# Coefficients sent straight to the partner's place, look-ups masked four tiles at a time, and all of U3 ahead of V0

**Profile.** How to read it: one execution, slowest core, us unless ns; L and a number is a source line. 1 busy time by engine, 2 the same in 40 slices (tenths; PEclk the granted TensorE clock), 3 DMA queues, 4 the chain that set the end, 5 groups by cost and what they waited for, 6 DMA issues and landing times. The chain is left out here.

```text
span 737.2 us, 6679 instructions; the slowest of 8 cores (729.1 to 737.2 us)
## 1 busy us (share of the span) xinstructions
PE 499.1 (68%) x2604; PEld 221.4 (30%) x2604; DVE 372.7 (51%) x854; ACT 65.2 (9%) x139; POOL 200.6 (27%) x135
## 2 busy tenths in 40 slices
PE   3899998998666766597913035043668579799974
PEld 0122333333111212255602034030444255543211
DVE  0500497411000100249789999999989757640002
ACT  0000012542000010011010001000100000100000
POOL 0000000000000000005383455668855823135400
PEclk9899999999999999897856565566879889999998
DMA  8999999999999999999999999999999999869994
GB/s 241 339 343 337 346 337 338 343 341 340 337 344 343 339 345 339 342 339 342 341 329 342 343 338 337 321 332 339 345 335 341 325 342 343 294 210 325 347 340 156
DMA packets 35221, 241.43 MB, mean 328 GB/s; under 512 B 5186, under 2 KB 5442, under 8 KB 5990
## 3 DMA queue, kind: packets, MB, share of 16 engines
q0 software_dynamic: 18432, 124.92, 49.8%
q1 hardware_dynamic: 16758, 116.09, 46.4%
HBM read 249.78 MB, written 0.52 MB: 340 GB/s over the span
## 5 line engine op out<-in xcount | busy, mean ns | idle before, releaser
L381 POOL DMA_INDIRECT ring<-exp_u,expert x64 | 111.8, 1746 | 288.0 <-DVE expert L1186 209.9
L752 PE MATMUL sc<-ring,spread 128*64 128x512 f32 x512 | 124.0, 633 | 41.7 <-DMA ring<-exp_v,expert_v 41.7
L1305 DVE SCALAR_TENSOR_TENSOR ring<-ring,x 128x2048 f32<-128x2048 f32 x64 | 143.2, 2289 | 11.4 <-DMA ring<-exp_u,expert 11.2
L385 POOL DMA_INDIRECT ring<-exp_v,expert_v x64 | 87.3, 1365 | 83.3 <-PE sc L752 69.5
L415 PE MATMUL z<-ring,xT 128*64 128x512 f32 x384 | 90.6, 602 | 19.9 <-DMA ring<-weights 19.8
L752 PEld LDWEIGHTS sc<-ring,spread 128*64 128x64 f32 x512 | 35.9, 143 | 120.9 <-issue 61.4
L668 PE MATMUL sc<-claims,hot_a 128*128 128x128 f32 x128 | 21.7, 349 | 53.8 <-DVE claims L1203 53.8
L712 PE MATMUL yps<-claims,hot_a 128*128 128x128 f32 x128 | 24.2, 376 | 33.9 <-DVE claims L1203 33.9
L415 PEld LDWEIGHTS z<-ring,xT 128*64 128x64 f32 x384 | 24.4, 136 | 72.3 <-issue 36.9
L415 PE MATMUL z<-ring,mT 128*64 128x512 f32 x128 | 31.0, 604 | 16.2 <-DMA ring<-weights 15.4
L1109 DVE BATCH_NORM_STATS2 bank_stat<-sc 128x6 f32<-128x512 f32 x2 | 1.4, 700 | 72.7 <-PE sc L752 72.6
(11 more groups left out here) (247 smaller groups left out, 528.2 us busy)
## 6 DMA issues: line engine op xcount, KB each, us to landing
ring<-weights SPq DMA_DIRECT2D x108, 1024.0 KB, 33.6
xT<-x_t SPq DMA_DIRECT2D x1, 1152.0 KB, 11.7
ring<-exp_u,expert POOLq DMA_INDIRECT x64, 24.9
ring<-exp_v,expert_v POOLq DMA_INDIRECT x64, 24.7
out<-y SPq DMA_DIRECT2D x2, 256.0 KB, 2.1
xT<-x_t SPq DMA_DIRECT2D x1, 384.0 KB, 3.7
par<-params SPq DMA_DIRECT2D x1, 272.0 KB, 14.3
con<-consts SPq DMA_DIRECT2D x1, 172.0 KB
```

The costliest lines, as they stand in the source:

```text
L381: pool.indirect_dma_start(ring[n % RING][:, :], None, exp_u, bass.IndirectOffsetOnAxis(ap=expert[:, unit, k:k + 1], axis=0)).then_inc(gath ...
L385: pool.indirect_dma_start(ring[n % RING][:, :], None, exp_v, bass.IndirectOffsetOnAxis(ap=expert_v[:, unit, k:k + 1], axis=0), bounds_chec ...
L752: m = pe.matmul(sc[T * e:T * e + T, b, :], spread[:, unit, k, :], w[:, c:c + B], start=False, stop=last)
L1305: dve.scalar_tensor_tensor(out=row, in0=row, scalar=1.0, in1=x2[:].rearrange("p c f -> p (c f)"), op0=ALU.mult, op1=ALU.mult, accum_out=hi ...
```

**Starting point.**

| | before |
|---|---|
| median of 3 runs | 737.99 us |
| the profiled execution | 738.98 us |
| its span, slowest core | 737.2 us |
| spans of the 8 cores | 729.1 to 737.2 us |
| TensorE busy | 499.1 us (68%) |
| VectorE busy | 372.7 us (51%) |
| GpSimd busy | 200.6 us (27%) |
| moved by DMA | 241.43 MB, mean 328 GB/s |

**Computes.**

```python
D_MODEL, SEQ, PEER_HEADS, N_KEYS, TOPK = 2048, 512, 8, 128, 16
def _peer_chunk(xc, w_peer_q, sub_keys_1, sub_keys_2, expert_u, expert_v):
    ...
    v1, i1 = lax.top_k(s1, TOPK)
    v2, i2 = lax.top_k(s2, TOPK)
    cand = (v1[..., :, None] + v2[..., None, :]).reshape(C, PEER_HEADS, TOPK * TOPK)
    cidx = (i1[..., :, None] * N_KEYS + i2[..., None, :]).reshape(C, PEER_HEADS, TOPK * TOPK)
    best, pos = lax.top_k(cand, TOPK)
    eidx = jnp.take_along_axis(cidx, pos, axis=-1).reshape(C, PEER_HEADS * TOPK)
    g = jax.nn.softmax(best, axis=-1).reshape(C, PEER_HEADS * TOPK)
    u = expert_u[eidx]
    h = jnp.einsum('cd,ced->ce', xc, u, preferred_element_type=jnp.float32)
    a = (jax.nn.gelu(h, approximate=False) * g).astype(xc.dtype)
    return jnp.einsum('ce,ced->cd', a, expert_v[eidx])
```

**Patch.**

`TILES` becomes U0 to U3 and then V0 to V3. The guest's coefficient is posted by a one-hot of the host's partition (`place_p`) and of its tile (`place_k`, 0 to 63) into `gates`, [128, 64], where it lies at the host's place, so the second look-up and `weighed_claims` for it are gone. The reading of a look-up is one multiplication of 512 columns on VectorE (`cut`) and four sums on ScalarE (`sum_up`). Picks of unit 0 may now be paired with each other too, and every unit goes through `lay_out`. VectorE's work of a unit lies between the dot products of the next one, and that of unit 3 behind all of them; on TensorE the look-ups of units 0 to 2 are ahead of the V tiles and those of unit 3 between the first few. The diff, cut to its core (declarations of semaphores and some small tiles, and empty lines, are left out):

```diff
@@ -105,10 +105,7 @@
     u = [[("u", unit, k) for k in range(TOPK)] for unit in range(UNITS)]
     v = [[("v", unit, k) for k in range(TOPK)] for unit in range(UNITS)]
-    seq = u[0] + u[1] + u[2]
-    for k in range(TOPK):
-        seq += [u[3][k], v[0][k]]
-    return seq + v[1] + v[2] + v[3]
+    return u[0] + u[1] + u[2] + u[3] + v[0] + v[1] + v[2] + v[3]
...
+        claims_at = at[0]
         claims = fixed("claims", [P, TOPK, NKEY])
         table = fixed("table", [P, NKEY])
-        gates = fixed("gates", [P, NKEY])
+        gates = fixed("gates", [P, UNITS * TOPK])
         half_id = fixed("half_id", [P, UNITS, 2, TOPK])
         expert_v = fixed("expert_v", [P, UNITS, TOPK], U32)
...
         hot_b = fixed("hot_b", [P, TOPK, NKEY], BF16)
+        at[0] = claims_at
+        posts = fixed("posts", [P, TOPK, UNITS * TOPK])
...
@@ -682,35 +679,31 @@
                         m = pe.transpose(tr[:, group % 2, P * q:P * q + P], hot_a[:, 4 * group + q, :], ident)
                     m.then_inc(first_turned, 1)
-            def look_up(unit, again=False):
-                if again:
-                    pe.wait_ge(gates_ready, unit + 1)
-                else:
-                    pe.wait_ge(table_ready, 1)
-                for group in range(4):
-                    n = n_look(unit, group, again)
+            def look_up(unit, lo=0, hi=4):
+                pe.wait_ge(table_ready, 1)
+                for group in range(lo, hi):
+                    n = 4 * unit + group
                     if n < 2:
                         pe.wait_ge(ln_set, 8)
                     else:
                         pe.wait_ge(look_read, n - 1)
-                    if not again:
-                        pe.wait_ge(first_t_ready, 4 * unit + group + 1)
+                    pe.wait_ge(first_t_ready, n + 1)
                     for q in range(4):
-                        m = pe.matmul(z[:, group % 2, P * q:P * q + P], hot_at[:, 4 * group + q, :],
-                                      (gates if again else table)[:, :], start=True, stop=True)
+                        m = pe.matmul(z[:, group % 2, P * q:P * q + P], hot_at[:, 4 * group + q, :], table[:, :],
+                                      start=True, stop=True)
                     m.then_inc(looked, 1)
-            def post_gates(unit):
-                pe.wait_ge(gates_weighed, unit + 1)
+            def post(unit):
+                pe.wait_ge(posts_ready, unit + 1)
                 if unit == 0:
                     pe.wait_ge(keys_read, UNITS - 1)
                 else:
                     pe.wait_ge(gates_ready, unit)
                 for k in range(TOPK):
-                    m = pe.matmul(yps[:, 0:NKEY], hot_a[:, k, :], claims[:, k, :], start=k == 0, stop=k == TOPK - 1)
-                m.then_inc(gated, 1)
+                    m = pe.matmul(yps[:, 0:UNITS * TOPK], hot_a[:, k, :], posts[:, k, :], start=k == 0, stop=k == TOPK - 1)
+                m.then_inc(posted, 1)
             for unit in range(1, UNITS):
                 unit_queries(unit)
@@ -729,14 +722,18 @@
                 claim_experts(unit)
             turn_first(0)
             look_up(0)
-            post_gates(0)
+            post(0)
+            turn_first(1)
+            look_up(1)
+            post(1)
+            turn_first(2)
+            look_up(2)
+            post(2)
             for b in range(2):
                 pe.matmul(sc[:, b, :], alpha_i[:, :], x1[:, b, :], start=True, stop=False)
             beside = {
-                (0, 3): lambda: (turn_first(1), look_up(1)), (0, 6): lambda: post_gates(1), (0, 8): lambda: look_up(1, True),
-                (0, 15): lambda: turn_first(2), (1, 0): lambda: look_up(2), (1, 2): lambda: post_gates(2),
-                (1, 4): lambda: look_up(2, True),
-                (1, 7): lambda: (turn_first(3), look_up(3)), (1, 9): lambda: post_gates(3), (1, 11): lambda: look_up(3, True),
+                (0, 0): lambda: (turn_first(3), look_up(3, 0, 2)), (0, 1): lambda: look_up(3, 2, 3),
+                (0, 2): lambda: look_up(3, 3, 4), (0, 6): lambda: post(3),
             }
             for unit in range(UNITS):
                 for k in range(TOPK):
@@ -889,9 +886,19 @@
                 for group in range(4):
                     act.wait_ge(first_turned, 4 * unit + group + 1)
                     if unit:
-                        act.wait_ge(looked, n_look(unit - 1, group, unit > 1) + 1)
+                        act.wait_ge(looked, 4 * unit - 3 + group)
                     act.activation(hot_at[:, 4 * group:4 * group + 4, :].rearrange("p k s -> p (k s)"), tr[:, group % 2, :],
                                    ACT.Copy).then_inc(first_t_ready, 1)
+            def sum_up(unit):
+                for group in range(4):
+                    act.wait_ge(look_cut, 4 * unit + group + 1)
+                    for q in range(4):
+                        k, c = 4 * group + q, P * q
+                        m = act.activation(z[:, group % 2, c:c + P], z[:, group % 2, c:c + P], ACT.Copy,
+                                           accum_out=found[:, unit % 2, k:k + 1])
+                    m.then_inc(look_read, 1)
             def table_out():
@@ -914,13 +921,11 @@
             unit_exp(3)
             table_out()
             unit_gelu(0)
-            first_out(0)
-            unit_gelu(1)
-            unit_gelu(2)
-            first_out(1)
-            first_out(2)
-            unit_gelu(3)
-            first_out(3)
+            for unit in range(UNITS):
+                first_out(unit)
+                sum_up(unit)
+                if unit + 1 < UNITS:
+                    unit_gelu(unit + 1)
             act.activation(root_warm[:, :], con[:, 0:1], ACT.Sqrt)
             norm_root(2)
@@ -1220,79 +1225,70 @@
                 if unit == 0:
                     dve.wait_ge(claimed, UNITS)
                 else:
-                    dve.wait_ge(first_turned, 4 * unit)
-                    dve.wait_ge(gated, unit)
+                    dve.wait_ge(posted, unit)
                 one_hot(hot_a, unit, 0).then_inc(again_ready, 1)
                 link(one_hot(hot_b, unit, 1))
-            def read_out(unit, dst, again=False):
-                for group in range(4):
-                    n = n_look(unit, group, again)
-                    dve.wait_ge(looked, n + 1)
-                    for q in range(4):
-                        k, c = 4 * group + q, P * q
-                        m = dve.scalar_tensor_tensor(out=z[:, group % 2, c:c + P], in0=z[:, group % 2, c:c + P], scalar=1.0,
-                                                     in1=hot_b[:, k, :], op0=ALU.mult, op1=ALU.mult,
-                                                     accum_out=dst[:, k:k + 1])
-                    m.then_inc(look_read, 1)
-                dve.wait_ge(look_read, n_look(unit, 3, again) + 1)
+            def cut(unit, group):
+                dve.wait_ge(looked, 4 * unit + group + 1)
+                bank = z[:, group % 2, :].rearrange("p (q b) -> p q b", q=4)
+                dve.tensor_tensor(bank, bank, hot_b[:, 4 * group:4 * group + 4, :], ALU.mult).then_inc(look_cut, 1)
             def decide(unit):
-                read_out(unit, found)
-                link(dve.tensor_tensor(other[:, :], found[:, :], names(unit), ALU.subtract))
+                dve.wait_ge(look_read, 4 * unit + 4)
+                link(dve.tensor_tensor(other[:, :], found[:, unit % 2, :], names(unit), ALU.subtract))
                 dve.scalar_tensor_tensor(out=eid[:, :], in0=half_id[:, unit, 0, :], scalar=float(NKEY), in1=half_id[:, unit, 1, :],
                                          op0=ALU.mult, op1=ALU.add)
                 dve.tensor_copy(other_i[:, 0, :], other[:, :])
-                if unit == 0:
-                    dve.tensor_scalar(later[:, :], other[:, :], CLAIM + TOPK * P - 0.5, None, ALU.is_gt)
-                else:
-                    dve.tensor_tensor(later[:, :], other[:, :], names(unit), ALU.is_gt)
+                dve.tensor_tensor(later[:, :], other[:, :], names(unit), ALU.is_gt)
                 link(dve.tensor_scalar(few[:, :], other[:, :], CLAIM + PICKS - 0.5, None, ALU.is_lt))
                 dve.scalar_tensor_tensor(out=paired[:, :], in0=other[:, :], scalar=CLAIM - 0.5, in1=few[:, :],
                                          op0=ALU.is_gt, op1=ALU.mult)
-                dve.tensor_scalar(other_i[:, 1, :], other_i[:, 0, :], T - 1, None, ALU.bitwise_and)
                 link(dve.tensor_tensor(guest[:, :], later[:, :], few[:, :], ALU.mult))
-                dve.tensor_copy(token[:, :], other_i[:, 1, :])
-                dve.tensor_tensor(host[:, :], paired[:, :], guest[:, :], ALU.subtract)
                 dve.scalar_tensor_tensor(out=expert_v[:, unit, :], in0=guest[:, :], scalar=float(ABSENT), in1=eid[:, :],
                                          op0=ALU.mult, op1=ALU.add).then_inc(expert_v_ready, 1)
+                dve.tensor_tensor(host[:, :], paired[:, :], guest[:, :], ALU.subtract)
```

(103 more changed lines are left out.)

**Predicted.** The prediction took transfers at 340 GB/s to bound the kernel, with V slots freed late: 604 us to the first freed slot + 136 of transfers + 12 of issue, latency and ending = 752 us, range 743 to 760.

**After the run.** Change in run time: +4.4%.

The changed kernel takes 770.55 us, the median of 4 runs (769.55 to 771.86), against 738.43 us before: the ratio is 1.0435, 95% interval 1.0411 to 1.0459, so it is 32.1 us slower. The direction was forecast; the time lies 10.6 us above the range.

What follows compares the result with a forecast made beforehand.

Steps and rivals of the forecast that it cites:

- the hole at 640 to 660 us: Kernel before: DMA share 0.59, about 8 us, TensorE's V products waiting for the last unit's second look-up; the change removes it.
- 48 dot products (106 us) and three rounds (59 us): VectorE after weigh(3) at 428.3 us: dot products of 2.2 us, rounds of 19.7 us, no idling, so mark(3) starts at 594.
- the 14 V gathers which fit the ring: V gathers possible before the first V slot is freed at 604 us; they were to be done about 20 us earlier.
- From 604 us 50 V gathers remain: Gathers left once the first V slot is free, each an estimated 0.88 of a full tile, 136 us of transfers.
- TensorE needs 1.94 us per tile and keeps up: V stage from 604 us: TensorE's time per tile is 124.0 / 64, against 3.08 us to transfer a full tile.
- the first wait in TensorE's list: TensorE's first V step contains turn_first(3), which waits for mark(3) behind all of U3; first V slot freed at 604 us.
- the sum: Forecast end time: 604 us to the first freed V slot + 136 of transfers + 12 for issue, latency and ending = 752 us.
- 136 of transfers: From 604 us: 50 V gathers x 0.88 of a full tile x 3.08 us at 340 GB/s.
- 2.5 of issue and latency: Allowance in us, added to the transfers of the remaining V gathers after 604 us.
- the 9.8 us of the sum: Time from the last V tile's landing (727.4 us before the change) to the kernel's end, by the chain of waits.
- The rate of 340 GB/s: Transfer rate over the whole span, taken as the kernel's bound; a full 1.05 MB tile takes 3.08 us.
- The named ways to the other side: Rounds cost VectorE much less, or cores draw more than 340 GB/s once neighbours starve: end at 730 us; faster 0.07.

Runs made afterwards that it cites:

- the run where V tiles ran up to it: Changed kernel with TensorE's post of unit 3 moved from ahead of V0's seventh tile to ahead of V1's seventh: 763.58 us, ratio 1.0326.

**Why the prediction was right in direction and short in size.**

The main cause of the outcome is that gathers stopped for want of a free ring slot. Against the 340 GB/s of a full stage the transfers of the changed kernel lack 45.4 us from 440 to 640 us, those of the kernel before 3.1 us, while all else gave 12 us back (by the slowest core of each profile). Two things hold the slots, VectorE's rounds of pairing among the U tiles and TensorE's side of them ahead of and among the V tiles, once U3 is ahead of V0. With TensorE's work of unit 3 alone moved from among the first V0 tiles to V1, the kernel took 755.5 us instead of 770.6. With VectorE's rounds of units 1 to 3 moved behind U3 (and TensorE's side to match), the stage from 520 to 600 us went from 254 to 334 GB/s and the kernel took 746.1 us. Of two kernels with the new rounds that differ in the order of the tiles alone, and have TensorE's work of units 2 and 3 late, the one with U3 ahead of V0 took 772.5 us, the one in turns 748.3; but in the first VectorE also stood 15.7 us for a look-up behind V tiles that had not landed. How much the order costs by itself is known only roughly: with the old rounds it was some 10 us on six of eight cores, and there too a round among the U tiles held the gathers up, 11.9 us at the longest. The best kernel run with the new rounds is still 7 us slower than the kernel before.

- The forecast that transfers bound the stage and that the hole at 640 to 660 us would go: right. That window moved 200 GB/s before and 317 after. About 2.1 us of transfers went, core by core, where 2 were expected from picks paired inside unit 0. But the forecast put the hole down to the second look-up of the last unit alone. In the kernel before, gathers paused 9.9 us at the post of that unit and 5.4 us at the look-up, and the change keeps the post.
- The forecast that VectorE, with 48 dot products (106 us) and three rounds (59 us), would reach unit 3's round at 594 us, and that TensorE would free no V slot before 604: right to within 2 us, 595.2 and 605.8 us. TensorE stood 10.9 us for that round, ahead of all V tiles. The Trainium skill, "TensorE: Matmul & The Clock Gate", section "The mechanism", says that matmuls start and end strictly in program order; the trace agrees, no V product ran in that wait.
- The forecast that the 14 V gathers which fit the ring would be done about 20 us before 604 us: wrong, without weight for the time. Each takes a slot that a U3 dot product frees, so the last three were issued from 591.6 to 596.4 us.
- The step that failed: "From 604 us 50 V gathers remain" and "TensorE needs 1.94 us per tile and keeps up", so that the transfers would run at full rate from there. They did not. TensorE's seventh V tile stands behind the post of unit 3, whose coefficients VectorE finishes only at 619 us, and from 620.2 to 630.4 us no gather is issued. With this post alone moved sixteen V tiles later the kernel took 763.6 us, so the post is worth 7.0 us, or 9.0 us with each kernel taken against the kernel before timed beside it. The prediction had counted the first wait in TensorE's list and not read the list on.
- In terms of the sum, the first slot came free at 605.8 us, 1.8 us late. From there to the last landing at 759.4 us it took 153.6 us, where the sum had 136 of transfers and 2.5 of issue and latency: 15.1 us more. From the last landing to the end it took the 9.8 us of the sum, and the span is 1.3 us below the measured median. Of the 15.1 us the post is 7 to 9. The other 6 to 8 us are argued from the trace and not tested: the first slots came free one by one, 3 us apart, so that even without the second pause 600 to 640 us moved only 250 GB/s; 640 to 720 us ran at 336 GB/s (0.9 us), and the queue ran thin at the end (312 GB/s from 720 to 759.4 us, 3 us).
- The amount of work was sized rightly: from 606.6 us to the end 46.6 MB were moved by the windows, against 50 x 0.88 x 1.05 = 46 MB in the sum. The rate of 340 GB/s was right by luck: it was read from a line that counts 249.78 MB of HBM reads in both kernels, where the mean of the bytes moved was 328 GB/s before; that full stages ran at 336 and 337 GB/s (520 to 640 us before) shows only in the windows.
- The named ways to the other side did not come: the rounds cost what their rows said, and the transfers ran no faster after the pauses (336 GB/s from 640 to 720 us).
- What the sum did not need but the page shows: transfers were short already before 520 us (303 against 332 GB/s), as the first full round lies among the U tiles. The prediction took them to be lost only at the end.

**What to carry to other kernels.**

Where one ring feeds two consumers, write down for each consumer in its program order every wait that stands between two releases, to the end of the list, not to the first one found; each can stop the loads although the engine is fast enough on average. Work that is needed only later should lie behind the uses that free slots: TensorE's side of the last round moved eighteen tiles later gave 15 us. Three rounds put in a row behind U3 opened a new hole (251 GB/s from 600 to 640 us); whether spreading them out would close it was not run. An edit that moves a wait must be followed to whoever waits for what it moved: putting a look-up behind tiles that have not landed stopped VectorE for 15.7 us.

**What the runs showed of the hardware.**

The gather instruction of GpSimd takes 0.98 to 1.0 us while VectorE is idle and mostly 1.9 to 2.8 us while VectorE runs its dot products. In a run of dot products one then follows another every 2.21 us, VectorE's own pace (527.5 to 558.6 us in the kernel with the rounds behind U3). The Trainium skill, "Advanced Engine Details and Errata", section "GPSIMD Details", says that GpSimd shares a read and a write interface with VectorE, in conflict with instructions that have two SBUF inputs, as the dot product has; these rows fit that, but no run here tells it from the freeing of slots at the same pace. A full tile takes 3.08 us to move at 340 GB/s, so even the slower gathers are issued faster than they are moved.

TensorE's granted clock makes a wait dearer than its length. In the changed kernel it was 0.54 over 520 to 600 us, near the lower of its two levels (1.2 GHz; the upper is 2.4), a stretch in which TensorE was busy for 29.8 of 80 us; in the kernel before it was 0.85 there, with 57.3 us busy. It was 1.00 from 606.6 to 619.2 us and 0.50 from 621 to 630 us, after a wait of 2.5 us for the coefficients of unit 3. The 32 instructions of that post took 6.6 us there, and 3.8 us at a clock of 1.00 in the run where V tiles ran up to it.
